# Attention epilogue of a hybrid encoder layer on Trainium2: its steps placed over more key-tile steps

## What was changed

Two bundles (after key tiles 1 and 6 of the next unit) become seven pieces, after tiles 1, 2, 4, 5, 6 and 7. The operations and their operands stay the same. The slot that the ones-matmuls borrow changes from `(g + 1) % 3` to `g % 3`.

```diff
-            def epi_A1(u):
+            def ep_copy(u):
                 act: oo = copy(ps_o)
-            def epi_A2(u, sla):
+            def ep_zz(u, sla):
                 pe:  ps_s[sla] = ones x acc32         (2 matmuls, f32)
+            def ep_rz(u, sla):
                 act: rz = Ln(ps_s[sla]); rz = Exp(-rz)
                 dve: oo = oo * rz; oo[0] = -lam * oo[1] + oo[0]
+            def ep_sq(u):
                 act: rz[1] = Square(oo[0])
-            def epi_B(u, slb):
+            def ep_ss(u, slb):
                 pe:  ps_s[slb][0] = ones x rz[1]      (1 matmul, f32)
+            def ep_rs(u, slb):
                 act: rz[0] = Ln(ps_s[slb][0]); rz[0] = Exp(-0.5 rz[0])
+            def ep_out(u):
                 dve: mixA = oo[0] * cst * rz[0]
             for g in range(NS + DEPTH):
                 if g < NS:
                     emit_S(g)
                 if g >= DEPTH:
                     gp = g - DEPTH
                     emit_PV(gp)
                     u1, kt1 = steps[gp]
                     if kt1 == NT - 1:
-                        epi_A1(u1)
-                        pendA = u1
-                    elif kt1 == 1 and pendA is not None:
-                        epi_A2(pendA, (g + 1) % NSL)
-                    elif kt1 == 6 and pendB is not None:
-                        epi_B(pendB, (g + 1) % NSL)
+                        ep_copy(u1)
+                        pend = u1
+                    elif pend is not None:
+                        if kt1 == 1:
+                            slot_a = g % NSL
+                            ep_zz(pend, slot_a)
+                        elif kt1 == 2:
+                            ep_rz(pend, slot_a)
+                        elif kt1 == 4:
+                            ep_sq(pend)
+                        elif kt1 == 5:
+                            slot_b = g % NSL
+                            ep_ss(pend, slot_b)
+                        elif kt1 == 6:
+                            ep_rs(pend, slot_b)
+                        elif kt1 == 7:
+                            ep_out(pend)
```

More of the change, by code:

```diff
@@ L613, in epi_A2 @@
                      reads=[R_oo, R_cst], writes=[R_oo])
+            def ep_sq(u):
                 S.op(act, lambda e: e.activation(out=rz[:, 1, :], in_=oo[:, 0, :], func=AF.Square), reads=[R_oo, R_rz], writes=[R_rz])
-            def epi_B(u, slb):
-                h, qb = units[u]
-                qblk = slice(qb * TB, (qb + 1) * TB)
+            def ep_ss(u, slb):
                 S.op(pe, lambda e: e.matmul(ps_s[slb][:, 0, :], lhsT=ones_f[:], rhs=rz[:, 1, :], start=True, stop=True),
                      reads=[R_rz, R_const], writes=[R_sl[slb]])
+            def ep_rs(u, slb):
                 S.op(act, lambda e: e.activation(out=rz[:, 0, :], in_=ps_s[slb][:, 0, :], func=AF.Ln, scale=1.0 / P, bias=EPS),
@@ L623, in epi_B @@
                 S.op(act, lambda e: e.activation(out=rz[:, 0, :], in_=rz[:, 0, :], func=AF.Exp, scale=-0.5), reads=[R_rz], writes=[R_rz])
+            def ep_out(u):
+                h, qb = units[u]
+                qblk = slice(qb * TB, (qb + 1) * TB)
                 S.op(dve, lambda e: e.scalar_tensor_tensor(out=mixA[:, h, qblk], in0=oo[:, 0, :], scalar=cst[:, CC_SG:CC_SG + 1],
@@ L626, in epi_B @@
                      reads=[R_oo, R_rz, R_cst], writes=[R_mix[h][qb]])
-            pendA = None
-            pendB = None
             NS = len(steps)
             DEPTH = 2
+            pend = None
+            slot_a = slot_b = 0
             for g in range(NS + DEPTH):
@@ L639, in build_nc @@
                     if kt1 == NT - 1:
-                        epi_A1(u1)
-                        pendA = u1
-                    elif kt1 == 1 and pendA is not None:
-                        epi_A2(pendA, (g + 1) % NSL)
-                        pendB = pendA
-                        pendA = None
-                    elif kt1 == 6 and pendB is not None:
-                        epi_B(pendB, (g + 1) % NSL)
[L648 to L651, removed]
+                        ep_copy(u1)
+                        pend = u1
+                        if gp == NS - 1:
+                            ep_zz(pend, 0); ep_rz(pend, 0); ep_sq(pend); ep_ss(pend, 1); ep_rs(pend, 1); ep_out(pend)
+                            pend = None
+                    elif pend is not None:
[13 more added lines that the diff above has]
+                            ep_out(pend)
+                            pend = None
             S.barrier()
```

## The program it belongs to

```python
def diff_attention(q, k, v, lam, rel_bias, subln_g, lambda_init):
    # 4 heads, each with two score maps of width 64 and one value of width 128
    s1 = einsum('bhqd,bhkd->bhqk', q1, k1) * scale + bias
    s2 = einsum('bhqd,bhkd->bhqk', q2, k2) * scale + bias
    attn = softmax(s1) - lam * softmax(s2)
    o = einsum('bhqk,bhkd->bhqd', attn, v)
    return rms_norm(o, subln_g) * (1.0 - lambda_init)
```

## Baseline

| what | value |
|---|---|
| three runs | 3768.0, 3941.85, 3973.36 us |
| the profiled execution: its own time | 3769.56 us |
| its span | 3768.1 us |
| PE busy in the span | 2660.8 us, 71% |
| ACT busy | 1856.6 us, 49% |
| DVE busy | 1849.6 us, 49% |
| chain that ended last | PE 55%, DVE 16%, ACT 15%, issue 9%, DMA 5% |
| granted TensorE clock, mean of each core | 0.854 to 0.856 |

### One profiled run, no edit

How to read it: one execution, slowest core, us unless ns; L and a number is a source line. 1 busy time by engine, 2 the same in 40 slices (tenths; PEclk the granted TensorE clock), 3 DMA queues, 4 the chain that set the end, 5 groups by cost and what they waited for, 6 DMA issues and landing times.

```text
span 3768.1 us, 37748 instructions; the slowest of 8 cores (3751.7 to 3768.1 us)
## 1 busy us (share of the span) xinstructions
PE 2660.8 (71%) x11206; PEld 967.5 (26%) x11206; DVE 1849.6 (49%) x2110; ACT 1856.6 (49%) x2340; POOL 15.7 (0%) x34
## 2 busy tenths in 40 slices
PE   0433433397777777777777777757898988988989
PEld 0211101163111111111111111113343443433434
DVE  2455565511776676667676777642212222222222
ACT  1364764611777777877777777751111111111121
POOL 0000000000000000000000000000000000000000
PEclk9966666598888888888888888878998999989989
DMA  6574000001000000000000000025233342343333
GB/s 131 144 113 78 0 6 0 6 17 27 13 1 1 1 1 1 1 1 1 1 1 1 1 1 1 1 66 147 89 101 112 100 124 78 101 123 101 101 101 90
DMA packets 222639, 186.62 MB, mean 50 GB/s; under 512 B 22100, under 2 KB 204500, under 8 KB 221432
## 3 DMA queue, kind: packets, MB, share of 16 engines
q1 hardware_dynamic: 220856, 159.03, 14.6%
q0 software_dynamic: 1584, 25.17, 4.7%
HBM read 192.55 MB, written 41.44 MB: 62 GB/s over the span
## 4 chain that ended last, share of the span: by engine, by line
PE 55%; DVE 16%; ACT 15%; issue 9%; DMA 5%; DVEq 0%; ACTq 0%; SPq 0%; POOL 0%; POOLq 0%
PE ps_ps_o L582 11%; PE ps_pg L734 8%; PE ps_pu L738 8%; PE ps_po L749 8%; PE ps_ps_s L561 5%; DVE ps_ps_s L567 3%; PE ps_pq L514 3%; PE ps_po L700 3%; ACT sb_PT L570 2%; DVE sb_accb L592 2%; PE ps_ps_s L606 2%; DMA sb_hblk<-x 2%; DVE sb_acc L598 2%; PE ps_pq L490 2%; ACT sb_PT L574 2%
## 5 line engine op out<-in xcount | busy, mean ns | idle before, releaser
L582 PE MATMUL ps_ps_o<-sb_PT,sb_Vt 128*128 128x512 bf16 x2048 | 698.7, 427 | 329.5 <-ACT sb_PT L570 145.1
L574 ACT ACTIVATE sb_PT<-ps_ps_s,sb_strip 128x1024 bf16<-128x1024 f32 x840 | 869.7, 1152 | 42.3 <-PE ps_ps_s L561 28.5
L561 PE MATMUL ps_ps_s<-sb_qT,sb_kT 64*128 64x512 bf16 x2048 | 437.5, 424 | 87.8 <-ACT sb_rz L608 39.5
L592 DVE TENSOR_TENSOR sb_accb<-sb_accb,sb_PT 128x1024 bf16<-128x1024 bf16 x512 | 353.1, 690 | 71.3 <-ACT sb_PT L574 51.8
L742 DVE TENSOR_TENSOR sb_actT<-ps_pu,sb_sg 128x512 bf16<-128x512 f32 x176 | 121.8, 692 | 510.3 <-PE ps_pu L738 494.8
L741 ACT ACTIVATE sb_sg<-ps_pg 128x512 f32<-128x512 f32 x176 | 105.1, 597 | 476.4 <-PE ps_pg L734 476.3
L749 PE MATMUL ps_po<-sb_wd,sb_actT 128*128 128x512 bf16 x1408 | 305.2, 379 | 0.0
L570 ACT ACTIVATE sb_PT<-ps_ps_s 128x1024 bf16<-128x1024 f32 x184 | 188.5, 1024 | 212.0 <-DVE ps_ps_s L567 181.9
L582 PEld LDWEIGHTS ps_ps_o<-sb_PT,sb_Vt 128*128 128x128 bf16 x2048 | 128.2, 98 | 624.3 <-issue 624.3
L598 DVE TENSOR_TENSOR sb_acc<-sb_acc,sb_accb 128x1024 f32<-128x1024 f32 x224 | 274.5, 1225 | 24.0 <-DVE sb_accb L592 0.9
L561 PEld LDWEIGHTS ps_ps_s<-sb_qT,sb_kT 64*128 64x128 bf16 x2048 | 101.6, 94 | 631.4 <-issue 631.4
(11 more groups left out here) (116 smaller groups left out, 2652.3 us busy)
## 6 DMA issues: line engine op xcount, KB each, us to landing
sb_wg<-w_gate_b SPq DMA_DIRECT2D x88, 512.0 KB, 4.2
sb_wu<-w_up_b SPq DMA_DIRECT2D x88, 512.0 KB, 5.1
sb_xt<-x SPq DMA_DIRECT2D x32, 512.0 KB, 3.3
sb_hblk<-x SPq DMA_DIRECT2D x32, 512.0 KB, 6.9
out<-sb_ot SPq DMA_DIRECT2D x32, 512.0 KB, 2.7
w_gate_b<-w_gate POOLq DMA_DIRECT2D x4, 1408.0 KB, 14.7
w_up_b<-w_up POOLq DMA_DIRECT2D x4, 1408.0 KB, 13.2
w_down_b<-w_down POOLq DMA_DIRECT2D x11, 512.0 KB, 5.6
```

The lines of the kernel that those rows point to most:

```text
L561: S.op(pe, lambda e, w=w, rows=rows: e.matmul(ps_s[sl][:, w, :], lhsT=kT[rows, h, ktl], rhs=qT[rows, h, qblk], start=True, stop=True), rea ...
L574: S.op(act, lambda e: e.activation(out=PT[pl][:], in_=ps_s[sl][:], func=AF.Exp, bias=strip32[:, h, cc:cc + 1]), reads=[R_sl[sl], R_strip], ...
L582: S.op(pe, lambda e, w=w: e.matmul(ps_o[:, w, :], lhsT=Vt[:, kt, h * P:(h + 1) * P], rhs=PT[pl][:, w, :], start=(kt == 0), stop=(kt == NT ...
L592: S.op(dve, lambda e: e.tensor_tensor(out=accb[ab][:], in0=accb[ab][:], in1=PT[pl][:], op=ALU.add), reads=[R_PT[pl], R_acc[ab]], writes=[R ...
```

## Timing with the edit

New time over old: 1.0154, so slower.

| kernel | time, us | ratio to the kernel before, 95% interval |
|---|---|---|
| before, its profiled execution | 3769.56 | |
| changed | 3826.26 (median) | 1.0154, 1.0136 to 1.0172 |

The changed kernel is 1.5% slower, about 57 us. Some executions of any kernel here run some per cent longer with a lower clock on one die; the ratios and times compared here rest on the others. The stretch behind attention did not change (1262.0 us before, 1261.9 now, from the last copy of `ps_o` to the end). From the first copy of `ps_o` to the last, 31 units later, it took 1519.6 us before (986.5 to 2506.1) and takes 1580.1 us now (983.4 to 2563.5), which is 1.95 us more for each unit. (The first copy comes 3.1 us earlier, in the trace of another core.)

The account below looks back on a forecast made before the run. The prediction took ScalarE to set the pace away from the diagonal. Added waits of about 5.0 us per unit against 4.9 removed, times 31, gave about 5 us more: 3775 us, range 3725 to 3825.

Parts of the forecast that it names:

- The rival: VectorE, posed with the experiments: placing pieces before its other work costs; slot alone would stay 3765 to 3780 us; no chance given.
- the size of the new stalls: ScalarE at the borrowed slot: waits 2.93 plus about 0.5 us, then 1.02 plus about 0.6 us, about 5.0 us per unit.
- the gain: ScalarE in the epilogue: waits of 1.74, 2.34 and 0.8 us per unit vanish, 4.9 us in all, 152 us over the kernel.
- the 5 us that the forecast added: Whole attention: net of added and removed waits, 31 x (5.0 - 4.9), about 5 us.
- the square's wait: ScalarE before the square: its 2.34 us per unit wait for VectorE should vanish, as it stands two steps behind.
- the waits of both Ln: ScalarE before each Ln: waits for its matmul, 1.74 and 0.8 us per unit, vanish because an exponential stands between.
- The cancellation of two terms: ScalarE per unit: about 5.0 us of new waits against 4.9 us removed, so no change beyond 2%, chance 0.80.
- backlog: Allowance around the sum over attention: 0.7 us per unit, 20 us, either way.

## Looking back

### Why the prediction was wrong: the right mechanism with two terms mis-sized

The forecast was no change, 3775 us, with a range up to 3825; the change measured 3826.26 us, 1.54% slower (1.36% to 1.72%).

**Main cause of the slowdown.** The borrowed PSUM slot. In each epilogue f32 matmuls by ones sum over partitions: first the softmax denominators (two matmuls), later the squares (one). The change lets them write the slot whose scores were issued in the same step. They must wait for that step's exponential, no longer run beside it, and keep the next scores behind them on TensorE. ScalarE, which sets the pace, sits idle through matmul and scores. With only the slot changed in the kernel before, it went from 3770 to 3868.7 us. With the steps spread but the sums back in the old slot (each sum and its Ln again in one step), it took 3679 us, 147 us less than the changed kernel. So the spreading helped, and the slot, with the separation of each Ln from its sum that came with it, took more than that back. With the new slots and places kept and the three matmuls made short, the kernel took 3696.94 us, 129 us less than the changed one, so most of the cost is the duration of the matmuls, once it is exposed. The rival, that the new places of the pieces cost by delaying VectorE's other work, does not hold: the spreading with the old slot was 2.4% faster than the kernel before, and ScalarE's waits for VectorE are 163.6 us in the changed kernel against 216.3 us before. What the separation of the Ln costs by itself was not run.

**The step that failed first: the size of the new stalls.** The prediction had ScalarE wait 3.4 us per unit (one head and 512 queries) at the first sum and 1.6 us at the second, 5.0 in all, and this total came out too small. Measured, the waits of exponentials for scores are 37.0 us in the kernel before and 225.3 us in the changed one, which is 6.1 us more for each of 31 units, or 33 us more than forecast in all. Putting the sums back one after the other gives 4.1 us for the first and 2.1 us for the second. The matmul part of the 5.0 us was 2.93 and 1.02 us, read from one epilogue before. Over all units the two sums were busy 2.62 and 1.62 us per unit in the kernel before, so the one epilogue was 0.3 us short in sum. In the changed kernel they are busy 3.61 and 1.97 us: 174.9 us in place of 133.0, because the f32 matmuls themselves became longer. The records of the first sum have a mean of 1054 ns in place of 792, those of the second 1088 in place of 906, and single records run from 592 ns to 1193 ns, a factor of two. In one epilogue of the changed kernel the granted clock was 0.51 of 2.4 GHz, its lower level of 1.2 GHz, from 1596 to 1600 us; over attention it fell from 0.86 to 0.84. The Trainium skill ("TensorE: Matmul & The Clock Gate", "Part 1: The HAM clock gate") gives the engine's clock a low state of 1.2 GHz and a high one of 2.4 GHz, set by how busy the engine has been recently. The shortest and longest records, 592 and 1193 ns, agree with the two levels. That the matmuls' duration is on the path was shown by shortening them with all waits kept: about 129 us of matmul time went, and 129 us of kernel time. By the same rate, as an estimate, the 41.9 us of longer matmuls are most of the miss: without them 3826 would be 3784 us.

**The second step that failed: the gain.** The prediction took off all of the 4.9 us per unit that ScalarE waited in the epilogue. The three waits fell from 151.8 to 17.1 us, which is 4.35 us per unit; 0.5 us per unit, 17 us, stayed. Most of that is 11.1 us before the square, which was to have none. Only two exponentials stand between it and the reciprocals; in one epilogue they took 2.10 us, and VectorE's two operations in the same time 1.23 and 0.75 us. The wait was again 11.1 us with short matmuls, so the stall at the first sum is not its cause; with the Ln one step earlier, and so three exponentials between, it was 2.3 us. The two errors together are 33 + 17 = 50 us, on top of the 5 us that the forecast added. Added and removed waits as measured, 188.3 - 134.7, give 54 us; the kernel lost 57. That this closes so well is partly luck: the other waits of ScalarE grew by 14 us, 10.5 of them for the bias additions, and its busy time in attention fell by 10 us, since more of its records overlap.

**What was right.** That ScalarE sets the pace; that most of the square's wait would go (72.6 to 11.1 us) with the waits of both Ln; that the slot makes the matmul wait for an exponential and the scores wait behind the matmul; and that removed and added waits are of the same order. The cancellation of two terms of about 150 us each was taken too firmly: an error of a fifth in one of them is over 30 us, more than the 20 us allowed for backlog.

**Why the slot changed at all.** A sum put in slot `(g + 1) % 3` is overwritten by the scores of the next step, so its Ln must stand in the same step. The change took slot `g % 3`, which stays untouched for two more steps but is the busy one. A third choice was open: slot `(g - 1) % 3`, whose scores are one step older, is overwritten only by step g + 2, so the Ln could still move one step back, as it does here. In one epilogue of the kernel before, the first sum starts at 1575.84 us; the exponential of the step ahead, which reads that slot, ended at 1574.83 us (start us, us, engine, line):

```profile
1573.59 1.24 ACT L574 ACTIVATE sb_PT<-ps_ps_s,sb_strip 128x1024 bf16<-128x1024 f32 x1
```

No run tried this slot. The Trainium skill ("PSUM — Partial Sum Buffer", "Specifications (TRN2)") gives eight banks of 512 f32 per partition. By that figure three slots of two banks and an accumulator of two fill them, and a fourth slot of its own has no room; no run here tried another division of them.

### What to carry to other kernels

When work borrows a buffer in a rotation, list for each buffer who reads it last and who overwrites it next, and take one that is free now. Here a tile just handed to the engine that sets the pace was the wrong one: what was hidden beside that engine became a stall of it. Separate pieces of a chain where the consumer is only waiting for another engine (here the square, which needed three exponentials in between), and when a separation seems to need a busier buffer, price that buffer first. And where a sum is a small difference of two large terms, take each from the mean over all units rather than from one epilogue, and size the added one also at the slower of its observed durations: with only the slot changed, the mean record of the first sum went from 792 to 1043 ns.

### What the runs showed of the hardware

Records of the same f32 ones-matmul took from 592 to 1193 ns in one kernel, and their mean went with how the matmul was placed. The first sum's mean was 780 ns with the steps spread and both sums in the old slot (attention's granted clock 0.89), 792 before (0.86), 1043 with only the slot changed (0.82) and 1054 in the changed kernel (0.84). What lowered the clock in an epilogue was not isolated. In one epilogue of the changed kernel TensorE waited 2.00 us for the copy of `ps_o` and then ran at 0.51; after the same wait of 2.00 us, in one epilogue of the kernel with both sums back, the granted clock was 1.00 from 1543 to 1563 us.
